# Short convolution in a decoder trunk: shifts by transfers within SBUF and taps on VectorE, in place of shifting products on TensorE

### What is the reference?

```python
def causal_depthwise_conv(u, w):          # u: (1, 256, 512), w: (3, 512)
    S = u.shape[1]
    up = jnp.pad(u, ((0, 0), (CONV_K - 1, 0), (0, 0)))
    y = w[0] * up[:, 0:S]
    for i in range(1, CONV_K):
        y = y + w[i] * up[:, i:i + S]
    return y

def hybrid_mixer(h, cos, sin, w_in, sinks, conv_w, head_norm_w, w_out):
    proj = h @ w_in
    ...
    attn = sliding_window_attention(q, k, v, sinks)
    gate_b = proj[..., V_END:CB_END]
    gate_c = proj[..., CB_END:CC_END]
    hc = proj[..., CC_END:]
    conv = gate_b * causal_depthwise_conv(gate_c * hc, conv_w)
    y = jnp.concatenate([attn, conv], axis=-1).reshape(B, S, N_MIX_HEADS, HEAD_DIM)
    y = rms_norm(y, head_norm_w.reshape(N_MIX_HEADS, HEAD_DIM)).reshape(B, S, MIX_WIDTH)
    return y @ w_out
```

### What was edited?

The conv input u is written back to SBUF as before. GpSimd then starts four transfers within SBUF that copy u one row and two rows down, into u_later and into the place of qT, and it zeroes the first rows. VectorE multiplies u by tap 2 and the shifted copies by taps 1 and 0, and adds the three. The twelve products, the split of the two taps, and the shifted identities are gone. The second unit of the output projection waits for the gated rows as before.

```diff
@@ gpsimd
             for l in range(L):
                 rsqrt(2 * l)
                 pool.dma_start(conv_row[:], conv_w[l].unsqueeze(0).partition_broadcast(P)).then_inc(s_conv, 16)
+                pool.wait_ge(s_u, l + 1)
+                u = proj[:, :, C0:C0 + CW]
+                for n, to in ((1, shifted[0]), (2, shifted[1])):
+                    pool.dma_start(to[n:P, :, :], u[0:P - n, :, :]).then_inc(s_shift, 16)
+                    pool.dma_start(to[0:n, 1, :], u[P - n:P, 0, :]).then_inc(s_shift, 16)
+                for n, to in ((1, shifted[0]), (2, shifted[1])):
+                    last = pool.memset(to[0:n, 0, :], 0.0)
+                last.then_inc(s_zero, 1)
                 rsqrt(2 * l + 1)
@@ scalar, mixer
-                act.wait_ge(s_tap, 2 * l + 1)
-                act.copy(tap1_hi[:], taps[0]).then_inc(s_tap_hi, 1)
                 for i, t in enumerate((1, 0)):
                     act.wait_ge(s_o, T * l + i + 1)
                     act.activation(squared[:, t, 0:AW], ps[:, 4 + t, :], ACT.Square).then_inc(s_hsq, 1)
-                act.wait_ge(s_tap, 2 * l + 2)
-                act.copy(tap0_hi[:], taps[1]).then_inc(s_tap_hi, 1)
@@ vector, mixer
-                link(last)
-                def tap(i, v):
-                    return dve.tensor_tensor(v, u, conv_row[:, i, :].unsqueeze(1).to_broadcast([P, T, CW]), ALU.mult)
-                tap(1, taps[0]).then_inc(s_tap, 1)
-                tap(0, taps[1]).then_inc(s_tap, 1)
+                last.then_inc(s_u, 1)
+                dve.wait_ge(s_u, l + 1)
+                def tap(i, to, of):
+                    return dve.tensor_tensor(to, of, conv_row[:, i, :].unsqueeze(1).to_broadcast([P, T, CW]), ALU.mult)
+                tap(2, hc, u)
...
                 by_head(xn[:, :, 0:AW], ps[:, 4:4 + T, :], rden[:]).then_inc(s_xn, 1)
-                for i in range(2):
-                    dve.wait_ge(s_tap_hi, 2 * l + i + 1)
-                    dve.tensor_tensor(taps_lo[i][:], taps[i], taps_hi[i][:].bitcast(F32),
-                                      ALU.subtract).then_inc(s_tap_lo, 1)
+                dve.wait_ge(s_zero, l + 1)
+                dve.wait_ge(s_shift, 64 * (l + 1))
+                tap(1, shifted[0], shifted[0])
                 turn_lo(3 * l + 1, range(2))
-                link(tap(2, hc))
-                dve.wait_ge(s_conv_ps, l + 1)
+                link(tap(0, shifted[1], shifted[1]))
+                link(dve.tensor_tensor(hc, hc, shifted[0], ALU.add))
                 dve.wait_ge(s_last, l + 1)
                 for t in range(T):
-                    link(dve.tensor_tensor(xn[:, t, AW:D], ps[:, 2 + t, :], hc[:, t, :], ALU.add))
+                    link(dve.tensor_tensor(xn[:, t, AW:D], hc[:, t, :], shifted[1][:, t, :], ALU.add))
                     dve.tensor_tensor(xn[:, t, AW:D], xn[:, t, AW:D], proj[:, t, B0:C0], ALU.mult).then_inc(s_gated, 1)
@@ tensor, mixer
-                def conv_sum():
-                    for part, v, written in ((0, taps_hi, s_tap_hi), (1, taps_lo, s_tap_lo)):
-                        for i in range(2):
-                            pe.wait_ge(written, 2 * l + i + 1)
-                            first, last = part == i == 0, part == i == 1
-                            pe.matmul(ps[:, 2, :], later_r[:, i, 0:P], v[i][:, 0, :], start=first, stop=last)
-                            pe.matmul(ps[:, 3, :], later_r[:, i, P:2 * P], v[i][:, 0, :], start=first, stop=False)
-                            mm = pe.matmul(ps[:, 3, :], later_r[:, i, 0:P], v[i][:, 1, :], start=False, stop=last)
-                    mm.then_inc(s_conv_ps, 1)
...
                 turn(3 * l + 1, 0)
-                pe.wait_ge(s_later, 1)
-                conv_sum()
                 pe.wait_ge(s_last, l + 1)
```

More of the change, by code:

```diff
@@ L112, in trunk @@
         kT = sb("kT", [P, N_KV, S], at=mixer_region)
[L114 to L127, removed]
+        sc = [sb("sc0", [P, 2, 4, P], at=mixer_region), sb("sc1", [P, 2, 4, 2 * P], at=mixer_region)]
+        pT = sb("pT", [P, 3 * N_Q, P], at=mixer_region)
+        u_later = sb("u_later", [P, T, CW], at=mixer_region)
+        shifted = [u_later[:], qT[:].rearrange("p a s -> p (a s)").rearrange("p (t c) -> p t c", t=T)]
         conv_row = sb("conv_row", [P, CONV_K, CW], at=mixer_region)
@@ L158, in trunk @@
         mask_own = sb("mask_own", [P, 4, P], BF16)
-        later = sb("later", [P, 2, 2 * P])
-        later_r = sb("later_r", [P, 2, 2 * P], F32R)
         norm_rows = sb("norm_rows", [3 * L * K, P])
@@ L233, in trunk @@
         s_ssq, s_rstd, s_xn = sem("squares_summed"), sem("rstd_ready"), sem("rows_normed")
-        s_hsq, s_later = sem("head_squares_ready"), sem("later_rounded")
+        s_hsq = sem("head_squares_ready")
         s_turn, s_thi, s_tlo = sem("rows_turned"), sem("xT_hi_written"), sem("xT_lo_written")
@@ L242, in trunk @@
         s_o = sem("attention_ready")
-        s_tap_hi, s_tap_lo = sem("tap_hi_written"), sem("tap_lo_written")
-        s_tap, s_conv_ps, s_gated = sem("taps_ready"), sem("conv_summed"), sem("conv_gated")
+        s_u, s_shift, s_zero, s_gated = (sem("conv_input_ready"), sem("conv_input_shifted"), sem("first_rows_zeroed"),
+                                         sem("conv_gated"))
         s_silu, s_hid = sem("silu_done"), sem("hidden_ready")
@@ L488, in _ @@
             pool.affine_select(mask_own[:], mask_own[:], [[0, 4], [-1, P]], ALU.is_ge, NEG, base=0,
-                               channel_multiplier=1)
-            link(pool.memset(later[:], 0.0))
-            for i in range(2):
-                last = pool.affine_select(later[:, i, :], later[:, i, :], [[-1, 2 * P]], ALU.not_equal, 1.0,
-                                          base=i + 1, channel_multiplier=1)
-            last.then_inc(s_const, 1)
+                               channel_multiplier=1).then_inc(s_const, 1)
             link(pool.memset(ones[:], 1.0))
@@ L1089, in mixer @@
                 if l == 0:
-                    dve.wait_ge(s_const, 3)
-                    dve.tensor_copy(later_r[:], later[:]).then_inc(s_later, 1)
                     cols = norm_cols[:, K * (2 * L + 1):K * (2 * L + 2)]
```

### What did one profiled run look like?

How to read it: one execution, slowest core, us unless ns; L and a number is a source line. 1 busy time by engine, 2 the same in 40 slices (tenths; PEclk the granted TensorE clock), 3 DMA queues, 4 the chain that set the end, 5 groups by cost and what they waited for, 6 DMA issues and landing times.

```text
span 1403.3 us, 18489 instructions
## 1 busy us (share of the span) xinstructions
PE 1390.2 (99%) x6537; PEld 1153.0 (82%) x6537; DVE 1126.3 (80%) x868; ACT 941.3 (67%) x799; POOL 75.9 (5%) x117
## 2 busy tenths in 40 slices
PE   9999999999999999999999999999999999999997
PEld 7888888888888888888888888888888888888886
DVE  6885445445697889888988988898888898889997
ACT  7654443445656777777777777777777777777775
POOL 2001000001001000200000020000002000000000
PEclk9999999999999999999999999999999999999999
DMA  9638555555524999999999999999999999999993
GB/s 347 207 101 285 181 192 196 181 195 188 175 94 161 385 379 381 381 395 390 347 395 382 375 386 394 365 374 385 375 383 385 393 359 378 389 369 369 398 394 154
DMA packets 188566, 440.69 MB, mean 314 GB/s; under 512 B 8497, under 2 KB 10593, under 8 KB 188513
## 3 DMA queue, kind: packets, MB, share of 16 engines
q1 hardware_dynamic: 184704, 425.79, 83.3%
q0 software_dynamic: 3712, 14.16, 2.6%
q10 hardware_dynamic: 96, 0.02, 0.0%
HBM read 432.08 MB, written 7.86 MB: 314 GB/s over the span
## 4 chain that ended last, share of the span: by engine, by line
PE 95%; DVE 2%; DMA 1%; ACT 1%; issue 0%; POOL 0%; DVEq 0%; SPq 0%; ACTq 0%; POOLq 0%
PE ps L1507 30%; PE ps L1509 30%; PE ps L1508 30%; PE ps L1783 2%; DMA raw<-in_moe_w_gate 1%; PE ps L1677 1%; PE ps L1527 1%; DVE lo L317 0%; PE ps L1790 0%; PE ps L1655 0%; PE ps L1666 0%; PE ps L1874 0%; DMA raw<-in_w_in 0%; PE ps L1858 0%; PE ps L1574 0%; ACT hi L312 0%
## 5 line engine op out<-in xcount | busy, mean ns | idle before, releaser
L317 DVE TENSOR_TENSOR lo<-raw,hi 128x2048 fp32r<-128x2048 f32 x401 | 913.0, 2289 | 217.1 <-ACT hi L312 216.2
L312 ACT CAST hi<-raw 128x2048 fp32r<-128x2048 f32 x401 | 768.8, 1918 | 292.6 <-PE ps L1509 287.2
L1507 PE MATMUL ps<-hi,xT_hi 128*128 128x512 f32 (+1 forms) x896 | 350.2, 391 | 0.8 <-DVE lo L1068 0.5
L1509 PE MATMUL ps<-hi,xT_lo 128*128 128x512 f32 (+1 forms) x896 | 346.0, 386 | 0.0
L1508 PE MATMUL ps<-lo,xT_hi 128*128 128x512 f32 (+1 forms) x896 | 345.4, 386 | 0.0
L1507 PE MATMUL ps<-hi,hT_hi 128*128 128x512 f32 x536 | 209.1, 390 | 0.0
L1509 PE MATMUL ps<-hi,hT_lo 128*128 128x512 f32 x536 | 208.6, 389 | 0.0
L1508 PE MATMUL ps<-lo,hT_hi 128*128 128x512 f32 x536 | 208.6, 389 | 0.0
L1509 PEld LDWEIGHTS ps<-hi,xT_lo 128*128 128x128 f32 x896 | 168.2, 188 | 34.4
L1507 PEld LDWEIGHTS ps<-hi,xT_hi 128*128 128x128 f32 x896 | 168.4, 188 | 34.1 <-issue 1.3
L1508 PEld LDWEIGHTS ps<-lo,xT_hi 128*128 128x128 f32 x896 | 168.5, 188 | 32.3
(11 more groups left out here) (267 smaller groups left out, 737.4 us busy)
## 6 DMA issues: line engine op xcount, KB each, us to landing
raw<-in_moe_w_gate SPq DMA_DIRECT2D x112, 1024.0 KB, 7.5
raw<-in_moe_w_up SPq DMA_DIRECT2D x112, 1024.0 KB, 8.0
raw<-in_moe_w_down SPq DMA_DIRECT2D x112, 1024.0 KB, 7.4
raw<-in_w_in SPq DMA_DIRECT2D x16, 1024.0 KB, 6.9
raw<-in_dense_w_gate SPq DMA_DIRECT2D x14, 1024.0 KB, 5.0
raw<-in_dense_w_up SPq DMA_DIRECT2D x14, 1024.0 KB, 5.0
raw<-in_dense_w_down SPq DMA_DIRECT2D x14, 1024.0 KB, 4.7
raw<-in_w_out SPq DMA_DIRECT2D x8, 1024.0 KB, 5.6
```

Source lines behind the costliest of these rows:

```text
L312: act.copy(hi[s % SPLIT][:], raw[s % RAW][:]).then_inc(s_hi, 1)
L317: dve.tensor_tensor(lo[s % SPLIT][:], raw[s % RAW][:], hi[s % SPLIT][:].bitcast(F32), ALU.subtract).then_inc(s_lo, 1)
L1507: pe.matmul(out_ap, a_hi, b_hi, start=start, stop=False, **kw)
L1509: return pe.matmul(out_ap, a_lo, b_hi, start=False, stop=stop, **kw)
```

### What were the times without the change?

| | |
|---|---|
| median of 3 runs | 1404.37 us (1403.98 to 1406.87) |
| profiled execution, its own time | 1405.0 us |
| span of its profile | 1403.3 us |
| TensorE products (PE) busy | 1390.2 us, 99% of the span |
| VectorE (DVE) busy | 1126.3 us, 80% |
| ScalarE (ACT) busy | 941.3 us, 67% |
| GpSimd (POOL) busy | 75.9 us, 5% |
| share of PE in the chain that ended last | 95% |

### What did the forecast say?

The prediction took TensorE and VectorE's chain to xn as about equally long bounds, with TensorE's saved 2.7 us per mixer becoming waiting. Two mixers added 2.0 to 1404.4, about 1406.5; it predicted 1406.6 us, range 1404.8 to 1411.0.

### Did it help?

New time over old: 1.0334, so slower.

The changed kernel took 1452.22 us (1451.7 to 1452.98) against 1405.17 us before (1403.98 to 1406.87), four runs each: a ratio of 1.0334, 95% interval 1.0321 to 1.0347. It is 47 us slower, and the time lies far outside the forecast range of 1404.8 to 1411.0 us. The span of the profiled execution is 1450.0 us, where it was 1403.3 us; TensorE's busy time hardly moved, 1389.8 us after 1390.2 us: its twelve products of each mixer are gone, but others ran longer at a lower granted clock. What came in is waiting.

The account below looks back on a forecast made before the run.

Parts of the forecast that it names:

- two paths are about equally long at the turn of xn: Before the turn at 84.98 us in the mixer: TensorE's own work and VectorE's chain, ending with xn at 84.8 us.
- VectorE's chain gets about 1.0 us longer in each mixer: VectorE up to xn: minus 0.1 to 0.2 us, plus 1.15 us, so xn comes about 1.0 us later.
- The shifts need 6 to 9 us and have a margin of 1 to 4 us: Transfers between conv input at 62.20 us and first shifted tile wanted near 72.05 us: perhaps 6 to 9 us.
- The strongest way to slower: Transfers sharing engines with weight loads land 2 to 3 us late per mixer, about 1411 us; slower had chance 0.38.
- 1404.4 + 2.0 us: Whole kernel: 2.0 us added to 1404.4 us for the later xn in two mixers, about 1406.5 us.

### Why was the prediction wrong?

The main cause: the shift by one row was a single transfer of 127 partitions, and such a transfer ran on one of the 16 DMA engines, row after row, at about 0.16 us for each 4 KB row. 127 rows are 20 us, and some more while other transfers shared that engine. VectorE waited 23.1 us and 22.8 us for it in the two mixers, TensorE waited behind VectorE, and the kernel took 1452.2 us in place of 1405.2 us. With that transfer cut into 112 and 15 rows, and nothing else touched, the wait was gone and the kernel took 1409.3 us. With the other shift recut so that it had 113 rows, the wait came back at 19.3 us, and it took 1444.3 us. The Trainium skill has the rule, in "DMA: Bandwidth & Descriptors", section "Why a DMA increments its semaphore by 16 and not by 1": a transfer is spread over the largest number of engines, up to 16, that divides its outermost dimension on both sides, so that 127 partitions get 1. The trace agrees, with 6.4% of 16 engines busy in the tail of the 113-row transfer, and the packet counts of the queue fit 14 engines for 126 rows and 15 engines for 15 rows. The same section of the Trainium skill tells of an exception for some copies issued from GpSimd, in which 127 partitions use all engines; these copies, also issued from GpSimd, were not of that kind.

Point by point:

- "TensorE is back to back, and two paths are about equally long at the turn of xn." Right. With every shift taken out, TensorE did not get to the turn earlier without its twelve products; it waited 4.0 us in each mixer, where it had waited 0.6 us, and its turn (the eight transposes of xn's conv half) started 1.4 us later, at 86.42 us after 84.98 us.
- "VectorE's chain gets about 1.0 us longer in each mixer, as one copy's time goes into a wait for xT_hi and one addition comes in." The mechanism is right, and the size a little small. (xT_hi and xT_lo are the high and the low part of the transposed xn.) With the shift in two pieces VectorE sat idle 0.98 us ahead of xT_lo, and the last step of xn started at 84.88 us, where it had started at 83.61 us; 0.1 us of these 1.27 us are from ahead of the convolution. That leaves 1.2 us in each mixer, 2.4 us in the two.
- "The shifts need 6 to 9 us and have a margin of 1 to 4 us." This is the step that failed. Its price came from four stores of 512 KB, which took 8.6 us in the median and have 128 rows each, and was carried over by bytes to a transfer of 508 KB with 127 rows. Cut into 112 and 15 rows the shift did behave so: the last landing came some 9 us after the first issue, in time for VectorE. As one transfer of 127 rows it took about 33 us from its issue at 62.8 us to 95.9 us.
- "The strongest way to slower is that the transfers are 2 to 3 us late, at about 1411 us." The mechanism, a wait of VectorE for the shifts, was the one that came; its size was 23 us in each mixer, not 2 to 3, because lateness was looked for in sharing with weight loads and not in the shape of the transfer.
- "1404.4 + 2.0 us." Without the slow transfer the kernel was 3.6 us slower than before (1409.3 after 1405.7 us), with an interval of 2.1 to 4.8 us from its ratio of 1.0015 to 1.0034; 2.0 us lies just below it. Without any shift it was 3.6 us too, with an interval of 1.7 to 4.4 us, and 2.0 us lies just inside. The later xn accounts for 2.4 us of it. What the sum had no term for is TensorE's clock. After its waits of 4.0 us in a mixer, a stretch at the lower of its two levels (1.2 GHz, half speed) could follow: in the profiled execution it had eight transposes take 1.58 us to the next product in place of 0.82 us, and the next products start 0.43 us apart in place of 0.23 us, some 1.6 us in all. It came in one mixer of the profiled execution with the shift in two pieces (span 1406.2 us), in both mixers of the one without shifts (1409.6 us), and in neither of the kernel before (1403.3 us). The other runs of these two kernels fit: those with a mean granted clock of 0.997 took 1406.1 to 1406.6 us, those at 0.995 and 0.996 took 1407.4 to 1410.4 us, and those at 0.993 and 0.994 took 1409.2 to 1411.6 us. The mean alone doesn't decide it, since the kernel before took 1404.4 to 1406.6 us at 0.995 and 0.996; it too has a stretch of lower clock, but behind the second mixer, from 430 us on. That the clock makes up the rest of the difference is what these numbers fit; no run held it apart.

In the changed kernel itself the clock was at half speed too, from about 77 us, early in TensorE's wait of 24.05 us, until 104 us, and the products behind the wait came 0.43 us apart. That added little: where TensorE waited 2.0 us for xn with the shift in two pieces, here the slower products filled that time, and the turn came 0.3 us after xn was there (109.12 us, with xn ready at 107.56 + 1.23 us).

### What carries over to other kernels?

Price a transfer by its shape as well as its bytes: count the partitions of every slice, and take a duration only from a transfer that is split in the same way. A shift of n rows makes slices of 128 - n rows; where 128 - n has no large divisor up to 16, as 127 has none, cut them into a piece that is a multiple of 16 and a small rest (112 + 15 here, 43 us). The shift by two rows, 126 = 14 x 9, needed no cut: beside those two pieces its 504 KB landed in 5.9 us. And where the products that are removed run in the shadow of another engine's chain, look at that chain: here the twelve products were worth nothing even with transfers in time, and behind the longer waits TensorE lost, in some mixers, some of its clock on top.

### What did the runs show of the hardware that was not expected?

- A transfer on one engine is also dear to issue. The 127-row shift held GpSimd 3.70 us, the 126-row shift 0.81 us, and the 113-row shift with its rest of 13 rows 3.89 us, while 112 and 15 rows took 1.34 us for both. GpSimd's queue had 2272 packets in the first mixer with the 127-row transfer, 2080 with the 113-row one, and 384 with neither, the additional ones nearly all under 512 bytes. That is about 15 more for each row (1888 / 127 and 1696 / 113). The counts fit one small packet for every engine without a share at every row of an engine that has one; what these packets do is not shown.
- A transfer confined to one engine can slow others. One weight load of 1 MB that was issued at 66.63 us, beside the 127-row shift, took 17.1 us to land, where loads of its kind take 5.1 us in the median, and its last packets moved in the stretch in which about one engine was busy. Beside the 113-row shift, whose issue ended some 2 us later, the same load took 6.3 us. No one waited for it here.
- With one semaphore for several transfers, the landing time by name misleads: the profile gave 28.0 us to a transfer of 4 KB, and with that one taken out, 28.7 us to the one of 504 KB that was then issued last. The slow one was the transfer issued first.
